# Two weight tiles of a decoder step, loaded through GpSimd's DMA queue instead of the sync engine's

## The chip, the cores and the metric

The kernel runs on one core of a Trainium2 chip. The metric is the device time of one execution in microseconds (us). Before the change it is 993.26 us, the median of three runs (993.08 to 993.61).

The engines are named as the profile names them: PE is TensorE (PEld its weight loads), DVE is VectorE, ACT is ScalarE, POOL is GpSimd, and SP is the sync engine, which only waits and issues DMAs (SPq is its queue). q1 is the queue of the DMAs that SP issues, q0 that of the DMAs that POOL issues.

## The reference

One inference step of a two-layer decoder trunk. A prompt of 256 positions and 8 samples of one position each (each with 256 cached positions) go through the same weights, 264 rows of width 1024 together. Each layer applies two token mixers to the same input, sparse attention with a compressed, a selected and a window branch, and gated linear attention; it merges them by gates, projects, normalizes, and applies a squared-ReLU MLP. The part that the change touches is the compression of blocks of keys and values for the first branch:

```python
def compress_blocks(rows, pe, w1, w2):
    B, T, G, dh = rows.shape
    nc = (T - CMP_LEN) // CMP_STRIDE + 1
    idx = jnp.arange(nc)[:, None] * CMP_STRIDE + jnp.arange(CMP_LEN)[None, :]
    blk = rows[:, idx] + pe[None, None, :, None, :]
    blk = blk.transpose(0, 1, 3, 2, 4).reshape(B, nc, G, CMP_LEN * dh)
    return jax.nn.gelu(blk @ w1) @ w2
...
    k_cmp = compress_blocks(full[:, :, 0], p['cmp_k_pe'], p['cmp_k_w1'], p['cmp_k_w2'])
    v_cmp = compress_blocks(full[:, :, 1], p['cmp_v_pe'], p['cmp_v_w1'], p['cmp_v_w2'])
```

`w1` is 2048 x 128 in fp32, 1 MB, once for keys and once for values. For a sample, `full` is the cached rows, read through a page table, with the new row behind them.

## The kernel before

Everything is fp32 in memory; large products are split into a high and a low part and run as three matmuls (lines 742 to 744). Activations lie transposed: 128 channels on the partitions, 264 rows along the free dimension.

**Weights.** A layer reads 61 weight tiles of 1 MB in a fixed order, through a ring of four buffers `wt` (RING, line 105). Tile t takes buffer t mod 4 and is loaded when tile t - 4 has been used: `load` (line 474) makes SP wait for that, then issues the DMAs; `tile_used` (line 439) names the semaphore and value that tell it, `landed` (line 573) those that tell that a tile has arrived. The order that matters here is: tiles 5 to 8 (T_GLA, eight gate chunks `gla0` to `gla7`, two to a tile), tiles 9 and 10 (T_GR, chunks `gr0` to `gr3`), tile 11 (the key compression's `w1`, T_CMP) and tile 12 (the value compression's), then tile 13 on (T_MG). Tile 11 takes the place of tile 7, free after `gla5`; tile 12 takes that of tile 8, free after `gla7`.

**The loop over samples.** On TensorE, sample s waits for its cached rows, transposes eight blocks of 128 x 128 of them (`pairs` and `keys`, line 688), scores sample s - 1 (line 849) and runs gate chunk 4 + s, whose 24 matmuls follow: `gla5` in sample 1, `gla7` in sample 3, `gr1` in sample 5. TensorE executes in the order in which this is written. After the loop come the two compressions, `hidden(0)` and `hidden(1)`: 32 matmuls each with tile 11 or 12 (line 891), and at their end two small ones with a sum that POOL makes.

**SP's queue** (the function that begins at line 457) is one list in program order, with waits in between. `cached(s)` issues one sample's rows: two pages of 256 KB into one of three staging buffers, 64 partitions each (line 496), and two window loads of 128 KB (lines 498 and 499). From s = 3 on it first waits until `keys` of sample s - 3 have been copied out of PSUM by DVE (line 1869) and its values by ACT (line 1390). The written order is: samples 0 to 2, tile 9, sample 3, tile 10, sample 4, tile 11, samples 5 and 6, tile 12, sample 7, tile 13.

**POOL's queue** (line 579 on) loads small weights, the norm vectors and the state of the linear attention (1 MB, line 619), waits until the new rows have been transposed, issues six stores of them (lines 625 to 631), and then waits for tile 11. With tile 11, and then with tile 12, it makes a weighted sum over position embeddings, 15 instructions each (lines 641 and 644). Then it copies the gates (line 647), copies the window cache (line 648), and works on two gate chunks' low parts and on the sums for the norms.

Of the kernel before, what the change touches and what calls it, by code (L numbers as in the profile page):

```python
# [103 lines left out]
def build(nc, A, O):  # L104
    RING = 4
    TILES = 61
    T_Q, T_KV, T_GLA, T_GR, T_CMP, T_MG, T_UP, T_OUT, T_M1, T_M2 = 0, 2, 5, 9, 11, 13, 21, 25, 29, 45
# [16 lines left out]
    def slot_of(l, t):  # L124

        return (l * TILES + t) % RING

    def gate_tile(e):

        return T_GLA + e // 2 if e < 12 else T_MG + (e - 12) // 2  # L130
# [18 lines left out]
    with ExitStack() as ctx:  # L149
        def sb(name, shape, dt=F32):  # L150
            return ctx.enter_context(nc.sbuf_tensor(name, shape, dt))
# [4 lines left out]
        def sem(name):  # L156
            return ctx.enter_context(nc.semaphore(name))
# [12 lines left out]
        wt = [sb(f"wt{i}", [128, 2048]) for i in range(RING)]  # L170
# [168 lines left out]
        par_in = Steps(sem("par_in"), 16 * 4)  # L339
        cache_in = [Steps(sem(f"cache_in{i}"), 16 * 3 * len(range(i, NS, 3))) for i in range(3)]  # L340
        mixers_done = Steps(sem("mixers_done"), 1)
        val_in = Steps(sem("val_in"), 16 * NS)
        val_copied = Steps(sem("val_copied"), NS)
        state_in = Steps(sem("state_in"), 64)
# [94 lines left out]
        def tile_used(l, p):  # L439

            if T_CMP <= p < T_CMP + 2:
                return ob.ready, ob.filled(l, ("hidk", "hidv")[p - T_CMP])
            if p >= T_M2:
                cg, kg = (p - T_M2) // 4, (p - T_M2) % 4
                if kg < 3:
                    return m2_part.sem, m2_part.at(l, 3 * cg + kg + 1)
                return acc.ready, acc.filled(l, f"m2_{2 * cg + 1}")
            if p < T_KV or T_M1 <= p < T_M1 + 2:
                bk, name = folds[1 if p < T_KV else 0][2 * (p - (T_Q if p < T_KV else T_M1)) + 1]
                return bk.ready, bk.filled(l, name)  # L450
            name = (f"kv{2 * (p - T_KV) + 1}" if p < T_GLA
                    else f"gla{2 * (p - T_GLA) + 1}" if p < T_GR else f"gr{2 * (p - T_GR) + 1}" if p < T_CMP
                    else f"mg{2 * (p - T_MG) + 1}" if p < T_UP else f"up{4 * (p - T_UP) + 3}" if p < T_OUT
                    else f"out{2 * (p - T_OUT) + 1}" if p < T_M1 else f"m1_{2 * (p - T_M1) + 1}")
            return acc.ready, acc.filled(l, name)
# [3 lines left out]
        def _(sp):  # L459
# [5 lines left out]
            for l in range(LAYERS):  # L465
                wl = lambda name: A[name][bass.ds(l, 1)].rearrange("a k n -> (a k) n")
# [7 lines left out]
                def load(t, parts):  # L474
                    if l * TILES + t >= RING:
                        free, v = tile_used(*divmod(l * TILES + t - RING, TILES))
                        sp.wait_ge(free, v)
                    for i, (dst, src) in enumerate(parts):
                        ins = sp.dma_start(dst, src)
                        ins.then_inc(w_landed[slot_of(l, t)], 16)  # L480
# [7 lines left out]
                def cached(s):  # L488

                    if s >= 3:  # L490
                        sp.wait_ge(val_copied.sem, val_copied.at(l, s - 2))
                        sp.wait_ge(tb.done, tb.emptied(l, f"keys{s - 3}"))
                    for pg in range(2):
                        page = sp.value_load(ptab[0:1, 2 * s + pg:2 * s + pg + 1], min_val=0, max_val=A["cache_nsa_kv"].shape[0] - 1)
                        src = A["cache_nsa_kv"][bass.ds(page, 1), bass.ds(l, 1)].rearrange("a b (i r) j g d -> (a b i) r (j g d)", r=2)
                        sp.dma_start(stg[s % 3][64 * pg:64 * pg + 64, :, :], src).then_inc(cache_in[s % 3].sem, 16)  # L496
                    win = A["cache_win_kv"][s, bass.ds(l, 1)].rearrange("a (i r) j g d -> (a i) r (j g d)", r=2)
                    sp.dma_start(stw[:, s % 3, :, :], win[:, :, 0:128]).then_inc(cache_in[s % 3].sem, 16)
                    sp.dma_start(Vs[:, 1, s, :, :], win[:, :, 128:256]).then_inc(val_in.sem, 16)

                for i in range(2):

                    dst = wt[slot_of(l, T_Q + i)][:, :].rearrange("p (k c g n) -> p k c g n", k=KD, c=2, g=2)
# [5 lines left out]
                        sp.dma_start(ptab[:, :], A["page_table"].rearrange("(a s) n -> a (s n)", a=1)).then_inc(table_in, 16)  # L509
                    cols(T_KV + i, w_in, OFF_KV + i * 256)  # L510

                def cmp_w1(i):
                    dst = wt[slot_of(l, T_CMP + i)][:, :].rearrange("p (k n) -> p k n", k=16)
                    src = wl(("cmp_k_w1", "cmp_v_w1")[i]).rearrange("(k p) n -> p k n", p=128)
                    load(T_CMP + i, [(dst[:, 8 * a:8 * a + 8, :], src[:, 8 * a:8 * a + 8, :]) for a in range(2)])

                def swap(n):

                    if n < 2:
                        sp.wait_ge(q_in.sem, q_in.at(l, 2 * n + 2))  # L520
                        dst, src = qS[:, 2 * n:2 * n + 2, :], qT[:, 2 * n:2 * n + 2, :]
                    else:
                        sp.wait_ge(acc.done, acc.emptied(l, f"kv{2 * n - 2}"))
                        dst, src = qS[:, n + 2, :], kvT[:, 2 * n - 2, :]
                    for h in range(2):
                        a, b = 64 * h, 64 * h + 32
                        sp.dma_start(dst[a:a + 32], src[b:b + 32]).then_inc(swap_in[n].sem, 16)
                        sp.dma_start(dst[b:b + 32], src[a:a + 32]).then_inc(swap_in[n].sem, 16)
# [11 lines left out]
                cached(3)  # L540
                cols(T_GR + 1, w_in, OFF_GR + 256)
                cached(4)
                cmp_w1(0)
                cached(5)
                cached(6)
                cmp_w1(1)
                cached(7)
                cols(T_MG, w_in, OFF_MG)
                for i in range(1, 8):
# [18 lines left out]
            sp.wait_ge(y_out, 48)  # L568


        parts_of = {**{T_Q + i: 4 for i in range(2)}, **{T_CMP + i: 2 for i in range(2)}, **{T_UP + i: 3 for i in range(4)}}

        def landed(l, t):

            return w_landed[slot_of(l, t)], sum(16 * parts_of.get(x % TILES, 1) for x in range(l * TILES + t + 1)
                                                if x % RING == slot_of(l, t))

# [2 lines left out]
        def _(pool):  # L580
# [16 lines left out]
            for l in range(LAYERS):  # L597
# [26 lines left out]
                for g in range(2):  # L624
# [5 lines left out]
                               kvtok[0:NS, 2, 0:512]).then_inc(stored, 16)  # L630
                pool.dma_start(O["win_kv_sample"][:, bass.ds(l, 1), PAST - 1].rearrange("s a j g d -> (s a) (j g d)"),
                               kvtok[0:NS, 2, 512:768]).then_inc(stored, 16)

                for j in range(2):
                    pool.wait_ge(*landed(l, T_CMP + j))
# [14 lines left out]
                for e in (14, 15):  # L650
                    pool.wait_ge(gate_hi_d.sem, gate_hi_d.at(l, e + 1))
                    t, cols = gate_tile(e), slice(128 * (e % 2), 128 * (e % 2) + 128)
# [29 lines left out]
        def _(pe):  # L682
# [20 lines left out]
            for l in range(LAYERS):  # L703
# [20 lines left out]
                def tile_in(t):  # L724
                    pe.wait_ge(*landed(l, t))
                    r = wt[slot_of(l, t)][:, :].rearrange("p (k n) -> p k n", k=KD)
                    return lambda k, n: r[:, k, n * 128:n * 128 + 128]
# [1616 lines left out]
```

## Time and profile before

| | |
|---|---|
| median of three runs | 993.26 us |
| the profiled execution | 996.09 us |
| its span, first to last instruction | 994.1 us |
| mean granted clock of TensorE | 0.976 of full speed |
| PE, PEld, DVE, ACT, POOL busy | 94%, 87%, 68%, 50%, 14% |
| DMA through q1 (SP) | 145.08 MB in 157730 packets |
| DMA through q0 (POOL) | 10.83 MB in 3200 packets |

The profile is of one execution, so times within it are set against its own 996.09 us. Busy shares are means over the whole span. The timeline of an engine lists instructions in order, with the idle time before an instruction in brackets and what ended it. The times of a layer repeat: layer 0's loop over samples runs from about 70 to 117 us, layer 1's from about 552 to 598 us. DMA rows say how many packets a queue moved in a stretch, how many MB, and what share of the 16 DMA engines' time they took; since packets overlap in an engine, shares can add to more than 100%.

### The profile page before, as it was taken

To read this page: it belongs to the slowest core of one execution; us is meant where nothing else is said; L and a number is where in the kernel's file an instruction comes from. 1 tells how busy PE (TensorE), PEld (TensorE's weight loads), DVE (VectorE), ACT (ScalarE), POOL (GpSimd) and SP (SyncE) were. 2 spreads that over 40 slices of the span, in tenths; PEclk is the share of its full clock that TensorE was granted. 3 is DMA by queue.
4 is the path that set the end of the run, shared out by engine and by line. 5 is a ranking of instruction groups with operands and counts; after the bars stand their busy time and mean duration, and the time that the engine had idled before them with its cause. 6 is when DMAs were issued, how large, how long until landed. Compare 5 with 4: busy or idle time off the path is not lost.

```text
span 994.1 us, 18765 instructions
## 1 busy us (share of the span) xinstructions
PE 930.5 (94%) x7523; PEld 864.8 (87%) x7523; DVE 677.2 (68%) x1304; ACT 498.0 (50%) x993; POOL 139.0 (14%) x202
## 2 busy tenths in 40 slices
PE   4998998989899999999999989999879999999996
PEld 4987787877799999999998878887769999999995
DVE  5666677777588886644487766776868789664444
ACT  5433335454556776534455324555455667653342
POOL 5011720000104000001140172100010400000110
PEclk9999999999999999999999999899999999999998
DMA  9878661232355555554787885322235555555531
GB/s 234 255 216 215 164 212 44 86 85 71 105 164 158 176 182 171 188 193 171 176 216 221 241 199 191 107 79 55 81 91 170 170 160 180 170 190 191 171 128 44
DMA packets 161016, 157.11 MB, mean 158 GB/s; under 512 B 21794, under 2 KB 155778, under 8 KB 160866
## 3 DMA queue, kind: packets, MB, share of 16 engines
q1 hardware_dynamic: 157730, 145.08, 49.9%
q0 software_dynamic: 3200, 10.83, 3.9%
q8 instruction: 60, 0.98, 0.4%
q14 instruction: 26, 0.21, 0.1%
HBM read 149.21 MB, written 9.24 MB: 159 GB/s over the span
## 4 chain that ended last, share of the span: by engine, by line
PE 70%; DVE 17%; SPq 3%; issue 3%; ACT 3%; DMA 3%; POOL 0%; DVEq 0%; ACTq 0%; POOLq 0%
PE acc L742 17%; PE acc L743 17%; PE acc L744 16%; PE o L891 3%; DVE wlo L1683 2%; PE tr L688 2%; PE acc L719 2%; DVE wlo L1755 2%; DVE st L1959 1%; DMA PS<-in_cache_win_kv 1%; SPq L496 1%; PE sc L949 1%; PE acc L758 1%; PE acc L760 1%; PE acc L759 1%
## 5 line engine op out<-in xcount | busy, mean ns | idle before, releaser
L1683 DVE TENSOR_TENSOR wlo<-wt,whi 128x1024 fp32r<-128x1024 f32 x176 | 209.7, 1227 | 94.1 <-ACT whi L1252 92.7
L1252 ACT ACTIVATE whi<-wt 128x1024 fp32r<-128x1024 f32 x176 | 177.1, 1048 | 86.9 <-PE acc L744 76.4
L742 PE MATMUL acc<-big_parts,whi 128*128 128x264 f32 x704 | 200.7, 285 | 1.1 <-DVE wlo L1683 0.7
L743 PE MATMUL acc<-big_parts,whi 128*128 128x264 f32 x704 | 199.6, 284 | 0.0
L744 PE MATMUL acc<-big_parts,wlo 128*128 128x264 f32 x704 | 199.4, 283 | 0.0
L744 PE MATMUL acc<-x_parts,wlo 128*128 128x264 f32 x528 | 153.9, 291 | 0.0
L742 PEld LDWEIGHTS acc<-big_parts,whi 128*128 128x128 f32 x704 | 132.6, 188 | 2.4 <-DVE wlo L1683 1.5
L743 PEld LDWEIGHTS acc<-big_parts,whi 128*128 128x128 f32 x704 | 132.6, 188 | 0.1
L744 PEld LDWEIGHTS acc<-big_parts,wlo 128*128 128x128 f32 x704 | 132.1, 188 | 0.0
L742 PE MATMUL acc<-h_parts,whi 128*128 128x264 f32 x416 | 118.2, 284 | 0.4 <-ACT onT L1309 0.4
L743 PE MATMUL acc<-h_parts,whi 128*128 128x264 f32 x416 | 117.8, 283 | 0.0
L744 PE MATMUL acc<-h_parts,wlo 128*128 128x264 f32 x416 | 117.8, 283 | 0.0
L742 PE MATMUL acc<-x_parts,h_parts 128*128 128x264 f32 x352 | 108.6, 308 | 4.3 <-DVE wlo L1755 4.3
L744 PEld LDWEIGHTS acc<-x_parts,wlo 128*128 128x128 f32 x528 | 103.9, 197 | 0.0
L743 PE MATMUL acc<-x_parts,h_parts 128*128 128x264 f32 x352 | 103.7, 295 | 0.0
L742 PEld LDWEIGHTS acc<-x_parts,h_parts 128*128 128x128 f32 x352 | 70.3, 200 | 13.0 <-issue 7.3
L1341 ACT ACTIVATE h_parts<-wt 128x1024 fp32r<-128x1024 f32 x44 | 46.3, 1051 | 67.0 <-PE acc L744 64.2
L742 PEld LDWEIGHTS acc<-h_parts,whi 128*128 128x128 f32 x416 | 78.3, 188 | 0.8 <-issue 0.8
L743 PEld LDWEIGHTS acc<-h_parts,whi 128*128 128x128 f32 x416 | 78.4, 188 | 0.0
L744 PEld LDWEIGHTS acc<-h_parts,wlo 128*128 128x128 f32 x416 | 78.0, 187 | 0.0
L743 PEld LDWEIGHTS acc<-x_parts,h_parts 128*128 128x128 f32 x352 | 70.4, 200 | 0.1
L1755 DVE TENSOR_TENSOR wlo<-wt,h_parts 128x1024 fp32r<-128x1024 f32 x40 | 49.7, 1247 | 9.5 <-ACT h_parts L1341 9.0
(394 smaller groups left out, 1815.1 us busy)
## 6 DMA issues: line engine op xcount, KB each, us to landing
wt<-in_mlp_w SPq DMA_DIRECT2D x64, 1024.0 KB, 5.4
wt<-in_w_in SPq DMA_DIRECT2D x34, 1024.0 KB, 6.2
wt<-in_w_out SPq DMA_DIRECT2D x8, 1024.0 KB, 5.2
BIG<-in_cache_nsa_kv SPq DMA_DIRECT2D x24, 256.0 KB, 3.9
wt<-in_w_in SPq DMA_DIRECT2D x16, 256.0 KB, 4.9
wt<-in_w_nsa_up SPq DMA_DIRECT2D x16, 256.0 KB, 4.1
wt<-in_w_gla_up SPq DMA_DIRECT2D x8, 512.0 KB, 5.1
out_win_kv_sample<-in_cache_win_kv POOLq DMA_DIRECT2D x2, 2040.0 KB, 13.1
```

The costliest lines, as they stand in the source:

```text
L496: sp.dma_start(stg[s % 3][64 * pg:64 * pg + 64, :, :], src).then_inc(cache_in[s % 3].sem, 16)
L688: return nc.tensor.transpose(out, in_, cst[p0:p0 + np_, C_ID + p0:C_ID + p0 + np_])
L719: ins = mm(bank[0:m, 0:NT], w(k, n), mv(k), start=(first and k == 0), stop=(last and k == kn - 1))
L742: mm(bank[:, 0:NT], w[0](k0 + k, n), hi(k0 + k), start=(first and k == 0), stop=False)
L743: mm(bank[:, 0:NT], w[0](k0 + k, n), lo(k0 + k), start=False, stop=False)
L744: ins = mm(bank[:, 0:NT], w[1](k0 + k, n), hi(k0 + k), start=False, stop=(last and k == kn - 1))
L758: mm(o, w[0](k, n), hi(k), start=(k == 0), stop=False)
L891: mm(b[:, 0:270], wk, rows, start=(lp == 0), stop=(lp == 15))
L1252: A_(whi[hi_buf(t)][:, 4 * a:4 * a + 4, :], wt[slot_of(l, t)][:, 1024 * a:1024 * a + 1024].rearrange("p (k n) -> p k n", k=4), ACT.Copy).t ...
L1341: A_(gate_hi(e), wt[slot_of(l, t)][:, :].rearrange("p (k n) -> p k n", k=KD)[:, :, 128 * n:128 * n + 128], ACT.Copy).then_inc(gate_hi_d.se ...
L1683: V.tensor_tensor(wlo[slot_of(l, t)][:, 4 * a:4 * a + 4, :], wt[slot_of(l, t)][:, 1024 * a:1024 * a + 1024].rearrange("p (k n) -> p k n", ...
L1755: V.tensor_tensor(wlo[slot_of(l, t)][:, :, cols], wt[slot_of(l, t)][:, :].rearrange("p (k n) -> p k n", k=KD)[:, :, cols], gate_hi(e), ALU ...
```

## The change

SP's function loses `cmp_w1` and its two calls. POOL issues the same four DMAs a layer, after its stores of rows and before the sums, each pair behind the wait that SP had for the same buffer. The arrival of these tiles is told by two semaphores of their own, `cmp_in`, and the buffers' counters no longer count them.

```diff
@@ -339,6 +339,7 @@
         par_in = Steps(sem("par_in"), 16 * 4)
         cache_in = [Steps(sem(f"cache_in{i}"), 16 * 3 * len(range(i, NS, 3))) for i in range(3)]
         mixers_done = Steps(sem("mixers_done"), 1)
+        cmp_in = [Steps(sem(f"cmp_in{i}"), 32) for i in range(2)]
         val_in = Steps(sem("val_in"), 16 * NS)
         val_copied = Steps(sem("val_copied"), NS)
         state_in = Steps(sem("state_in"), 64)
@@ -509,11 +510,6 @@
                         sp.dma_start(ptab[:, :], A["page_table"].rearrange("(a s) n -> a (s n)", a=1)).then_inc(table_in, 16)
                     cols(T_KV + i, w_in, OFF_KV + i * 256)
 
-                def cmp_w1(i):
-                    dst = wt[slot_of(l, T_CMP + i)][:, :].rearrange("p (k n) -> p k n", k=16)
-                    src = wl(("cmp_k_w1", "cmp_v_w1")[i]).rearrange("(k p) n -> p k n", p=128)
-                    load(T_CMP + i, [(dst[:, 8 * a:8 * a + 8, :], src[:, 8 * a:8 * a + 8, :]) for a in range(2)])
-
                 def swap(n):
 
                     if n < 2:
@@ -540,10 +536,8 @@
                 cached(3)
                 cols(T_GR + 1, w_in, OFF_GR + 256)
                 cached(4)
-                cmp_w1(0)
                 cached(5)
                 cached(6)
-                cmp_w1(1)
                 cached(7)
                 cols(T_MG, w_in, OFF_MG)
                 for i in range(1, 8):
@@ -568,10 +562,12 @@
             sp.wait_ge(y_out, 48)
 
 
-        parts_of = {**{T_Q + i: 4 for i in range(2)}, **{T_CMP + i: 2 for i in range(2)}, **{T_UP + i: 3 for i in range(4)}}
+        parts_of = {**{T_Q + i: 4 for i in range(2)}, **{T_CMP + i: 0 for i in range(2)}, **{T_UP + i: 3 for i in range(4)}}
 
         def landed(l, t):
 
+            if T_CMP <= t < T_CMP + 2:
+                return cmp_in[t - T_CMP].sem, cmp_in[t - T_CMP].at(l, 32)
             return w_landed[slot_of(l, t)], sum(16 * parts_of.get(x % TILES, 1) for x in range(l * TILES + t + 1)
                                                 if x % RING == slot_of(l, t))
 
@@ -630,6 +626,13 @@
                                kvtok[0:NS, 2, 0:512]).then_inc(stored, 16)
                 pool.dma_start(O["win_kv_sample"][:, bass.ds(l, 1), PAST - 1].rearrange("s a j g d -> (s a) (j g d)"),
                                kvtok[0:NS, 2, 512:768]).then_inc(stored, 16)
+
+                for j in range(2):
+                    dst = wt[slot_of(l, T_CMP + j)][:, :].rearrange("p (k n) -> p k n", k=16)
+                    src = A[("cmp_k_w1", "cmp_v_w1")[j]][bass.ds(l, 1)].rearrange("a (k p) n -> p (a k) n", p=128)
+                    pool.wait_ge(*tile_used(l, T_CMP + j - RING))
+                    for a in range(2):
+                        pool.dma_start(dst[:, 8 * a:8 * a + 8, :], src[:, 8 * a:8 * a + 8, :]).then_inc(cmp_in[j].sem, 16)
 
                 for j in range(2):
```

## Rows read from the trace of the kernel before

**Rows 1.** The page, part 1: engine, busy us, share of the span, instructions.

```profile
PE 930.5 (94%) x7523; PEld 864.8 (87%) x7523; DVE 677.2 (68%) x1304; ACT 498.0 (50%) x993; POOL 139.0 (14%) x202
```

**Rows 2.** TensorE's timeline, sample starts: start, us, instruction [idle before <-releaser].

```profile
79.76 0.82 PE L688 MATMUL tr<-cst,mgT 128*128 128x128 f32 x6
...
84.76 0.82 PE L688 MATMUL tr<-cst,BIG 128*128 128x128 f32 x6
...
91.00 0.87 PE L688 MATMUL tr<-cst,BIG 128*128 128x128 f32 x6 [1.08 <-DMA PS<-in_cache_win_kv]
...
98.48 0.94 PE L688 MATMUL tr<-cst,mgT 128*128 128x128 f32 x6 [2.28 <-DMA PS<-in_cache_win_kv]
...
110.45 0.88 PE L688 MATMUL tr<-cst,BIG 128*128 128x128 f32 x6 [0.18 <-DMA PS<-in_cache_win_kv]
...
571.79 0.82 PE L688 MATMUL tr<-cst,BIG 128*128 128x128 f32 x6
...
579.70 0.88 PE L688 MATMUL tr<-cst,mgT 128*128 128x128 f32 x6 [2.77 <-DMA PS<-in_cache_win_kv]
...
591.31 0.87 PE L688 MATMUL tr<-cst,BIG 128*128 128x128 f32 x6
```

**Rows 3.** Windows by sample: length; busy us of engines; granted clock, DMA, GB/s.

```profile
98.48:105.11 6.63, 6.62 (x37) 5.14 (x38) 4.10 (x7) 0.40 (x1) 6.00 (x9) 0.74 1.04 251
...
586.33:591.31 4.98, 4.98 (x39) 4.26 (x37) 4.19 (x7) 2.03 (x4) 4.59 (x7) 1.00 0.96 260
```

**Rows 4.** SP's queue in order of time: start, us of issuing, DMAs.

```profile
79.06 0.60 SPq L479 DMA_DIRECT2D wt<-in_w_in  x1
...
80.52 1.92 SPq L496 DMA_DIRECT2D BIG<-in_cache_nsa_kv  x2
...
82.47 0.60 SPq L498 DMA_DIRECT2D PS<-in_cache_win_kv  x1
...
83.80 3.81 SPq L479 DMA_DIRECT2D wt<-in_cmp_k_w  x2
...
88.42 4.02 SPq L496 DMA_DIRECT2D mgT<-in_cache_nsa_kv  x2
...
564.38 0.61 SPq L498 DMA_DIRECT2D PS<-in_cache_win_kv  x1
```

**Rows 5.** DMA issues in 82.4 to 82.8, then 564.3 to 564.8: KB, us to landing.

```profile
PS<-in_cache_win_kv SPq DMA_DIRECT2D x1, 128.0 KB, 8.5
...
PS<-in_cache_win_kv SPq DMA_DIRECT2D x1, 128.0 KB, 6.8
```

**Rows 6.** DVE's timeline: sample 2's keys copied out, layer 0.

```profile
83.55 0.69 DVE L1869 COPY PT<-tr 128x512 f32<-128x512 f32 x1
```

**Rows 7.** POOL's timeline, layer 0, with its DMA issues.

```profile
8.83 0.95 POOL L603 DMA_DIRECT2D wsm<-in_w_in  x1 [4.09 <-issue]
...
69.88 0.54 POOL L631 DMA_DIRECT2D out_win_kv_sample<-BIG  x1
...
96.02 0.61 POOL L641 TENSOR_TENSOR xla<-wt,lv 128x256 f32<-128x256 f32 x1 [25.60 <-DMA wt<-in_cmp_k_w]
```

**Rows 8.** DMA queues, 22.0 to 22.5 us: packets, MB, share of 16 engines.

```profile
q0 software_dynamic: 22, 0.09, 89.0%
...
q1 hardware_dynamic: 21, 0.02, 26.7%
```

**Rows 9.** DMA queues, 82 to 83 us: a gate tile alone.

```profile
q1 hardware_dynamic: 368, 0.36, 108.2%
```

**Rows 10.** DMA queues, 73 to 74 us: POOL's stores beside a gate tile.

```profile
q0 software_dynamic: 77, 0.25, 61.5%
...
q1 hardware_dynamic: 155, 0.16, 44.6%
```

**Rows 11.** DMA queues, 85 to 86 us: pages of the cache.

```profile
q1 hardware_dynamic: 87, 0.21, 103.0%
```

**Rows 12.** DMA queues, 570 to 571 us: the key-weight tile on SP's queue.

```profile
q1 hardware_dynamic: 576, 0.29, 120.0%
```


## The prediction

> **What bounds the kernel now.** I read the page's engine row first: TensorE is busy for 94% of the span [rows 1], so only stretches where it stands idle, and what follows on them, can move with a change of loads. The change touches one place, which both layers pass: the loop over the eight samples, where TensorE transposes sample s's cached rows, scores the sample before and runs one gate chunk. So next I read TensorE's timeline for the starts of the samples, to see which of them are held and by what [rows 2]. Sample 2 starts at 79.76 and sample 3 at 84.76: 5.00 us for a sample that is not held. Sample 4 starts at 91.00, held 1.08 by a cached window load. Sample 5 starts at 98.48, held 2.28 by the next one. Sample 7 starts at 110.45. Unheld it would start at 84.76 + 4 x 5.00 = 104.76, so layer 0 loses 5.69 us here. Layer 1 has its sample 4 on time at 571.79, its sample 5 at 579.70 after 2.77 idle, and sample 7 at 591.31.
>
> The windows by sample show a second part of the price [rows 3]: the sample that follows the long hold takes 6.63 us, at a granted clock of 0.74 in the mean (that is, partly at 1.2 GHz), against 4.98 at full clock. So a hold of 2.28 or 2.77 costs 6.63 - 4.98 = 1.65 more behind it; the hold of 1.08 was not followed by one. In layer 1 the unheld sample 7 would start at 571.79 + 3 x 4.98 = 586.73, so 4.58 is lost there. Together 10.27 us is all that this loop can give back.
>
> The third view is SP's queue [rows 4]. Its order is: second tile of the gate columns, 79.06; sample 4's rows; key-weight tile, 83.80; sample 5's rows. The two issues of the key-weight tile take SP 3.81 us, and the two pages of sample 5 behind it 4.02, where sample 4's two pages took 1.92: SP is held up at issuing. The landing times [rows 5] tie this to TensorE: sample 4's window rows, issued at 82.47, land 8.5 us later, at 90.97, just when sample 4 starts. In layer 1 they are issued at 564.38 and land at 571.18, 0.6 before they are wanted.
>
> **The change part by part.**
> *SP loses four issues a layer.* In layer 0 it is free for sample 5 at 83.80 instead of after 83.80 + 3.81 = 87.61. It then waits for sample 2's keys to be copied out, which DVE ends at 83.55 + 0.69 = 84.24 [rows 6]. So sample 5's loads start some 3.4 us sooner, and no weight tile holds SP up within them.
>
> *POOL gains two waits and four issues a layer.* Its stores of rows end at 69.88 + 0.54 = 70.42, and until 96.02 it only waits for the key-weight tile [rows 7]. The added waits fall into that idle time: the first ends with gate chunk 5, when sample 2 starts at 79.76 (TensorE runs in order), the second with gate chunk 7, at the start of sample 4 if that is not held, 89.76. Each issue has 128 x 8 runs; the small-weights load with as many runs took POOL 0.95. So the key tile is issued from 79.8 to 81.7, the value tile from 89.8 to 91.7. Behind the second wait are queued the 30 weight sums and the small copy of the gates; the sums now start near 91.7 instead of 96.02, so nobody waits longer for them. Cost: nothing, covered by 25.60 us of idle POOL. Without that cover it would be 4 x 0.95 = 3.8 a layer.
>
> *The transfers change places.* This is the term that decides. The key tile was behind sample 4's rows in SP's queue; now it flows from about 81 beside the gate tile issued at 79.06 and ahead of sample 4's rows. No row shows a weight tile on POOL's queue, so I bound how much later sample 4's rows land. Below: 0, when all of it fits into time that SP's queue leaves; a gain I exclude, since those rows had only the gate tile ahead of them before. Above: POOL's state load, also in runs of 512 B, beside a weight tile [rows 8]. In half a microsecond POOL's queue passed 22 packets with 0.09 MB and SP's 21 with 0.02 MB: packets by turns, but POOL's are four times as large. At 0.18 MB a microsecond the tile's 1.05 MB needs 5.8 us, in which SP's queue passes 5.8 x 0.04 = 0.23 MB, worth 0.6 us at the 0.36 MB a microsecond of a gate tile alone [rows 9]; the delay is 5.2. Between: POOL's stores of 128 partitions beside a weight tile [rows 10], 0.25 + 0.16 = 0.41 MB a microsecond in sum, so 1.05 / 0.41 = 2.6. I take 2.6. The state load fills 64 partitions at a time, and SP's own loads of 64-partition pages are slow too, 0.21 MB a microsecond at a full share [rows 11]; the weight tile fills all 128, as the stores do. On SP's queue it passed at 0.29 MB a microsecond [rows 12], 3.6 us, inside the bounds.
>
> The page "DMA: Bandwidth & Descriptors" of the Trainium skill (section Queues, rings and completion order) says that each DMA engine takes turns among the queues by whole packets, and rows 8 agree: 22 against 21. It speaks against this change: larger packets on POOL's queue would let the weights overtake the cached rows. The same page of the Trainium skill (section Issuing engines are not separate DMA queues) says that issuing from another engine saves the sequencer's issue time alone, and that this is small beside the transfer; rows 4 have 3.81 us of it, off TensorE's path, and by that rule the sum would stay close to 993.
>
> *Sum, layer 0.* Sample 4's rows land at 90.97 + 2.6 = 93.57. TensorE wants them at 89.76, is held 3.8 us, longer than both holds that were followed by a low clock, so I add 1.65. Sample 5 is then due at 93.57 + 5.00 + 1.65 = 100.2. Its rows landed at 98.48 before; the value tile ahead of them adds 2.6, the earlier issue takes off 3.4: 97.7, in time. Sample 7: 93.57 + 3 x 5.00 + 1.65 = 110.22 against 110.45, 0.2 gained. What is late next is sample 7's own load, which held it 0.18 before [rows 2]: the same bytes lie ahead of it, issued no later, so I add nothing for it.
> *Sum, layer 1.* 571.18 + 2.6 = 573.78, held 2.0; this is between the hold of 1.08 and that of 2.28, and I charge the 1.65. Sample 7: 573.78 + 3 x 4.98 + 1.65 = 590.37 against 591.31, 0.9 gained (2.6 if the clock stays up).
> Together 1.2 us. What follows the loop on TensorE has no idle that an earlier start would run into, so it carries through. The profiled execution took 996.09 (span 994.1), 2.83 above the median of the runs; I take 1.2 off the median: 992.1. A measurement of this kernel can tell about 0.2% from no change, 2.0 us, so this is no change.
>
> **The rivals.**
> *The rows are hardly held.* The delay stays at 1 us or less, because the transfers mix even better than in rows 10 and SP, no longer held up, keeps its queue full. Then layer 0's sample 4 starts at 92.0 and its sample 7 at 107.0, 3.5 sooner; layer 1's at 572.2 and 587.1, 4.2 sooner: 985.6. For it: SP's lost time in rows 4, and the weights are wanted late, so that any order that feeds the samples helps. Against it: the weights now start before sample 4's rows, not after, and sample 7's load, with the same bytes ahead of it, would have to land 3.4 us sooner than it did.
> *The weights overtake at the state load's rate.* Slower: the delay is 5.2. Layer 0: 96.17 + 16.65 = 112.82, 2.4 later; layer 1: 576.38 + 16.59 = 592.97, 1.7 later; 4.1 together, 997.4. It decides from a delay of about 3.2, where the two layers cancel. For it: rows 8, the one load by POOL in runs of 512 B, and in layer 0 the value tile, issued from 89.8, can still catch the last of sample 4's rows. Against it: 128 partitions instead of 64.
> *The move does not happen in time.* POOL could issue later than SP did only if it were busy at 79.8; rows 7 show it idle from 70.42. I give this 0.02.
>
> **How the numbers follow.** Chances: the forecast 0.40, hardly held 0.33, overtaken 0.25, the rest 0.02. Faster by over 0.2% takes the second case and the 0.05 of the first in which layer 1's clock stays up: 0.38. Slower takes the third case and the rest: 0.27. The first case's remainder is within 0.2%: 0.35. Bounds: a delay of 0 gives 110.45 - 106.0 = 4.45 and 591.31 - 586.73 = 4.58, so 984.2; overtaking gives 997.4. The range leaves out the tip of the fast end and reaches a little past the slow one: 985.2 to 997.8. The forecast's own range, delays of 1.9 to 3.3, is 990.7 to 993.5.
>
> **What would show it.** Right: the key tile issued by POOL near 79.8 and, two samples before 571.79, 561.8; SP's sample 5 loads from about 84.2; sample 4 held for 3 to 4.5 us in layer 0 and about 2 in layer 1; no hold at sample 5; sample 7 near 110 and 590. If sample 4 starts before 92, the transfers mix better than I think; if after 95, the weights overtake. Wrong altogether: a hold at samples 6 or 7, or a wait of TensorE for the weights or their sums.

## The result, and the profile after

The changed kernel takes 999.84 us in the median of five runs (998.12 to 1002.43), against 993.61 for the kernel before beside it (993.08 to 995.59): a ratio of 1.0052, 95% interval 1.0036 to 1.0068. It is slower by half a per cent. 992.1 was predicted with a range to 997.8, and slower had a chance of 0.27. The profiled execution took 998.89 us.

The page's engine row, in the form of [rows 1]:

```profile
PE 929.3 (93%) x7523; PEld 864.4 (87%) x7523; DVE 678.1 (68%) x1304; ACT 498.1 (50%) x993; POOL 147.7 (15%) x210
```

POOL has eight instructions more, TensorE the same number and no more busy time than in [rows 1]. What grew is TensorE's idle time. Its sample starts answer to [rows 2] (start, us, instruction, idle before); the idle time before a sample is called its hold:

```profile
80.30 0.82 PE L691 MATMUL tr<-cst,mgT 128*128 128x128 f32 x6
...
95.62 1.54 PE L691 MATMUL tr<-cst,BIG 128*128 128x128 f32 x6 [5.17 <-DMA PS<-in_cache_win_kv]
...
102.73 0.82 PE L691 MATMUL tr<-cst,mgT 128*128 128x128 f32 x6
...
112.97 0.82 PE L691 MATMUL tr<-cst,BIG 128*128 128x128 f32 x6
...
577.12 0.87 PE L691 MATMUL tr<-cst,BIG 128*128 128x128 f32 x6 [4.14 <-DMA PS<-in_cache_win_kv]
...
593.81 0.82 PE L691 MATMUL tr<-cst,BIG 128*128 128x128 f32 x6
```

One hold a layer, at sample 4, in place of holds of 1.08 and 2.28 at samples 4 and 5 in layer 0 and 2.77 at sample 5 in layer 1. Sample 5 (102.73) is held no more, as was forecast, but sample 4 starts after 95, which the prediction had named as the sign that the weights overtake. The sample behind each hold runs at a low clock, as in [rows 3] (length, busy us of the engines, granted clock, DMA share, GB/s):

```profile
95.62:102.73 7.11, 7.11 (x36) 5.62 (x37) 4.22 (x7) 0.40 (x1) 6.41 (x10) 0.68 1.05 215
...
577.12:583.72 6.60, 6.60 (x36) 5.17 (x37) 4.66 (x7) 0.40 (x1) 5.97 (x9) 0.74 1.07 227
```

The loop is best measured whole, from sample 2 to the first product of the compression. The same windows of after, then of before:

```profile
80.30:119.78 39.48, 34.28 (x228) 28.12 (x227) 23.79 (x45) 11.77 (x23) 26.17 (x34) 0.91 0.84 195
562.83:600.63 37.80, 33.66 (x229) 27.66 (x228) 24.14 (x44) 11.77 (x23) 25.39 (x33) 0.95 0.83 203
```

```profile
79.76:117.33 37.57, 34.02 (x229) 27.64 (x228) 23.21 (x44) 11.77 (x23) 19.24 (x27) 0.95 0.87 205
561.80:598.18 36.38, 33.61 (x229) 27.59 (x227) 23.60 (x44) 11.77 (x23) 19.38 (x27) 0.95 0.85 211
```

77.28 us against 73.95: 3.33 more. What is left of the span is 997.0 - 77.28 = 919.7 after and 994.1 - 73.95 = 920.2 before, so between these two executions the whole difference lies in the two loops.

Why sample 4 waits is seen at its window rows. SP's queue (start, us of issuing) and the landings of the issues at 82.90 and 565.37 (KB, us to landing), which answer to [rows 4] and 5:

```profile
82.90 0.83 SPq L499 DMA_DIRECT2D PS<-in_cache_win_kv  x1
...
85.56 1.79 SPq L497 DMA_DIRECT2D mgT<-in_cache_nsa_kv  x2
```

```profile
PS<-in_cache_win_kv SPq DMA_DIRECT2D x1, 128.0 KB, 12.7
...
PS<-in_cache_win_kv SPq DMA_DIRECT2D x1, 128.0 KB, 11.7
```

They were issued as before but took 12.7 and 11.7 us instead of 8.5 and 6.8: 4.2 and 4.9 more. POOL's part ([rows 7]) is:

```profile
80.76 1.84 POOL L635 DMA_DIRECT2D wt<-in_cmp_k_w  x2 [9.80 <-PE acc L747]
90.98 1.76 POOL L635 DMA_DIRECT2D wt<-in_cmp_v_w  x2 [8.38 <-PE acc L747]
92.84 0.64 POOL L644 TENSOR_TENSOR xla<-wt,lv 128x256 f32<-128x256 f32 x1
```

The key tile's packets flow from 84 to 92. The queues in 88 to 89 and 89 to 90 us (packets, MB, share of 16 engines):

```profile
q1 hardware_dynamic: 34, 0.12, 50.1%
q0 software_dynamic: 34, 0.11, 56.3%
...
q0 software_dynamic: 41, 0.17, 70.4%
q1 hardware_dynamic: 41, 0.07, 26.6%
```

34 packets against 34, 41 against 41; in 86 to 87 it was 39 of POOL's against 32, in 87 to 88 39 against 38. From the issue of the gate tile ahead of sample 4's rows until these have landed, the queues move (after, 79.60 to 95.60; then before, 79.06 to 90.97):

```profile
q1 hardware_dynamic: 2841, 2.97, 76.9%
q0 software_dynamic: 288, 1.05, 26.1%
```

```profile
q1 hardware_dynamic: 4179, 3.22, 105.5%
```

The whole key tile is through by then, and together it is 4.02 MB instead of 3.22. In the page's table of queues, POOL's queue has 4352 packets and 15.03 MB, where it had 3200 and 10.83: 1152 packets more for 4.2 MB, 3.6 KB each. SP's queue lost 157730 - 149410 = 8320 packets with the same bytes, 0.5 KB each. The runs of 512 B of `w1` are one packet each on SP's queue, and on POOL's they go in packets of mostly 4 KB.

### The profile page after: what moved, and what is told of

It is laid out like the page before. It is cut to its first block, busy times and chain, and to the rows that moved or that the text cites. A ratio compares the mean times of both kernels' runs of the same rounds, so it can differ in the third digit from the quotient of the medians.

```text
span 997.0 us, 18765 instructions
## 1 busy us (share of the span) xinstructions
PE 929.3 (93%) x7523; PEld 864.4 (87%) x7523; DVE 678.1 (68%) x1304; ACT 498.1 (50%) x993; POOL 147.7 (15%) x210
## 3 DMA queue, kind: packets, MB, share of 16 engines
q1 hardware_dynamic: 149410, 140.89, 47.6%
q0 software_dynamic: 4352, 15.03, 5.7%
## 4 chain that ended last, share of the span: by engine, by line
PE 72%; DVE 16%; DMA 4%; issue 3%; ACT 3%; SPq 2%; POOL 0%; DVEq 0%; ACTq 0%; POOLq 0%
PE acc L745 17%; PE acc L746 17%; PE acc L747 17%; PE o L894 3%; PE tr L691 3%; DMA PS<-in_cache_win_kv 2%; DVE wlo L1686 2%; PE acc L722 2%; DVE wlo L1758 2%; DVE st L1962 1%; PE sc L852 1%; PE sc L952 1%; PE acc L761 1%; PE acc L763 1%; PE acc L762 1%
```

## The experiments

The theory after the result was: on POOL's queue the tile moves in large packets, takes turns packet by packet with SP's queue, and so passes ahead of the cached rows that lie in it. Its rivals: the early start alone does it, whatever the queue; POOL's queue has a price of its own; or SP's hold-up at issuing is what counts. Every kernel ran beside the kernel before on the same chip. The column "loops" is the sum of the two windows above in the profiled execution, "rest" its span less the loops. TensorE's holds at sample 4 are in layer 0 and 1. The first four kernels were one set of runs, the 4 KB packets, "POOL behind the rows" and the two "one sample later" a second, the two repeats and "key behind sample 6" a third, the last kernel a fourth.

| kernel | median us | ratio, 95% interval | held at 4 | loops | rest |
|---|---|---|---|---|---|
| before again | 995.06 | 0.999 (0.9973 to 1.0006) | 0.75, 0 | 74.28 | 920.9 |
| key tile alone by POOL | 999.30 | 1.0039 (1.0024 to 1.0054) | 4.87, 3.67 | 75.62 | 921.0 |
| value tile alone by POOL | 1003.39 | 1.0081 (1.006 to 1.0102) | 0, 0 | 79.72 | 920.0 |
| both by ACT, 512 B packets | 991.37 | 0.9966 (0.9949 to 0.9982) | 2.61, 1.05 | 69.08 | 920.2 |
| both by ACT, 4 KB packets | 998.71 | 1.0022 (1.0004 to 1.0039) | 4.92, 3.71 | 77.10 | 918.8 |
| the same again | 999.19 | 1.0051 (1.0035 to 1.0067) | 2.81, 3.66 | 73.60 | 921.2 |
| the change again | 999.95 | 1.0056 (1.0038 to 1.0074) | 5.51, 4.96 | 77.88 | 919.8 |
| POOL behind the rows | 995.42 | 0.9982 (0.9964 to 0.9999) | 1.06, 0 | 74.38 | 919.1 |
| SP, one sample later | 992.29 | 0.9956 (0.9937 to 0.9974) | 0, 0.41 | 67.53 | 920.1 |
| ACT, one sample later | 990.97 | 0.9938 (0.992 to 0.9955) | 1.92, 0 | 69.60 | 920.0 |
| SP, key behind sample 6 | 987.77 | 0.993 (0.9906 to 0.9954) | 0.29, 0.96 | 66.00 | 920.0 |
| the change, sample 5 waits | 997.48 | 1.0024 (1.0009 to 1.004) | 2.51, 2.61 | 76.13 | 919.8 |

The rest is 918.8 to 921.2 in all twelve, while the loops run from 66.0 to 79.7. So the loops are where these kernels differ. A single execution is a rough measure of its kernel, as the two runs in 4 KB packets show (77.10 and 73.60); the medians decide. Between sets the medians have their limit too: the kernel in 4 KB packets has 1.0022 in one set and 1.0051 in another, so a difference of 0.3% between rows of different sets decides nothing.

**The kernel before, once more.** No edit.

> The kernel before, unchanged, for a second profile: the first one's execution was 2.8 us above the median of its runs, so its holds may be longer than usual. If the loop's holds vary from run to run, this profile has other holds at samples 4 and 5 than 1.08 and 2.28 (layer 0), 0 and 2.77 (layer 1), and a span nearer 991. If they are fixed, the same holds within 0.3 us and the 2.8 us lie elsewhere. The time is that of before within 0.2%.

995.06, no difference. The span is 995.2, not nearer 991, and its loops are 74.28 us (73.95 in the first trace). Sample 5 is held in layer 0 by

```profile
100.34 1.47 PE L688 MATMUL tr<-cst,mgT 128*128 128x128 f32 x6 [3.42 <-DMA PS<-in_cache_win_kv]
```

where [rows 2] had 2.28, and sample 4 by 0.75 instead of 1.08. The kernel before ranged from 992.34 to 999.34 in the 29 runs beside it. Both profiled executions are above the middle: 996.09, and 997.30 here.

**One tile at a time.** Two kernels, each with one tile on POOL's queue and the other in its old place on SP's:

```diff
-                for j in range(2):
+                for j in (0,):     # the other kernel: (1,)
                     dst = wt[slot_of(l, T_CMP + j)][:, :].rearrange("p (k n) -> p k n", k=16)
```

> Only the key tile is moved to POOL's queue, the value tile stays in SP's at its old place. Theory 1 (the key tile overtakes sample 4's rows): this alone has the whole loss: sample 4 is held 4 to 5.5 us in both layers, samples 5 to 7 hardly, time 4 to 7 us above before. Theory 2 (the loss comes from the value tile, or from two tiles in POOL's slower queue together): sample 4 held under 2, time within 2 us of before.

> Only the value tile is moved to POOL's queue, the key tile stays in SP's at its old place. Theory 1: sample 4 is held as before (0 to 1.5), and the value tile, issued when gate chunk 7 ends, overtakes sample 5's rows instead: sample 5 held 3 to 6, time 0 to 4 above before. Theory 2: no longer hold at sample 4 or 5 than before if the key tile is at fault for another reason, or the whole loss of 5 us if the value tile is.

The key tile alone holds sample 4 as the change does, and loses nearly as much (1.0039 against 1.0052):

```profile
94.89 1.54 PE L697 MATMUL tr<-cst,BIG 128*128 128x128 f32 x6 [4.87 <-DMA PS<-in_cache_win_kv]
...
575.98 1.54 PE L697 MATMUL tr<-cst,BIG 128*128 128x128 f32 x6 [3.67 <-DMA PS<-in_cache_win_kv]
```

The value tile alone is worse: 8.1 us above before, where 0 to 4 was expected, and clearly more than the key tile alone. (Its 1.0081 against 1.0052 for both together is between two sets.) Its longest hold, 8.61 where 3 to 6 was expected, is at sample 5 of layer 0. The rows are that hold, SP's queue there, and the queues in 95 to 96 us:

```profile
103.89 1.54 PE L697 MATMUL tr<-cst,mgT 128*128 128x128 f32 x6 [8.61 <-DMA PS<-in_cache_win_kv]
```

```profile
86.71 4.84 SPq L497 DMA_DIRECT2D mgT<-in_cache_nsa_kv  x2
91.59 0.60 SPq L499 DMA_DIRECT2D PS<-in_cache_win_kv  x1
```

```profile
q0 software_dynamic: 53, 0.20, 89.8%
q1 hardware_dynamic: 11, 0.04, 16.2%
```

With the key tile still on SP's queue, sample 5's pages are held up at issuing (4.84) and its window rows issued at 91.59. By then POOL has issued the value tile (90.30), and in the stretch shown POOL's queue moves 0.20 MB to 0.04 of SP's. In the change the same rows are issued at 87.39, and sample 5 is not held. So the two moves don't add up (1.0039 and 1.0081 alone, 1.0052 together): what a tile costs depends on which rows lie in SP's queue when its packets come.

**Another queue at the same points.** ACT issues the tiles after the same gate chunks, with the same access patterns:

```diff
                         evac(f"gla{4 + s}", glT[:, 4 + s, :])
+                        if s in (1, 3):
+                            j = s // 2
...
+                            act.wait_ge(*tile_used(l, T_CMP + j - RING))
+                            for a in range(2):
+                                act.dma_start(dst[:, 8 * a:8 * a + 8, :], src[:, 8 * a:8 * a + 8, :]).then_inc(cmp_in[j].sem, 16)
```

> Both tiles are issued from ACT's queue, at the same points (after gate chunks 5 and 7), so they are as early as from POOL and beside SP's queue, but go in packets of 512 B as SP's do, not 4 KB. Theory 1a (queues take turns by packets, and POOL's packets are large): sample 4's rows with their 4 KB pages are delayed by 0 to 2 us, held 0 to 2.5, time 990 to 996. Theory 1b (what is issued early takes its share of bytes from any queue): the hold at sample 4 is 4 to 5 as from POOL, time 998 to 1001.

It is faster than the kernel before, though ACT issues the key tile at 80.24, where POOL did at 80.76. The hold at sample 4, and what the queues move from the gate tile's issue to the landing (79.32 to 92.75):

```profile
92.77 1.54 PE L685 MATMUL tr<-cst,BIG 128*128 128x128 f32 x6 [2.61 <-DMA PS<-in_cache_win_kv]
```

```profile
q1 hardware_dynamic: 2387, 2.44, 70.6%
q10 hardware_dynamic: 1993, 1.01, 39.0%
```

In 86 to 87 us, beside pages, the queues have

```profile
q10 hardware_dynamic: 218, 0.11, 67.8%
q1 hardware_dynamic: 31, 0.10, 52.5%
```

So neither the early start nor the freed SP is the loss by itself. And nearly the whole tile (1.01 of 1.05 MB) has passed ahead of sample 4's last rows here too, in packets of 512 B. What is less is SP's own queue: 2.44 MB instead of 2.97. That doesn't fit the theory, by which only the weights are in the way.

**The packets' size alone.** The same kernel with one edit to the source's order, so that each partition's share of a half tile is 4 KB that lie together:

```diff
-                            src = A[("cmp_k_w1", "cmp_v_w1")[j]][bass.ds(l, 1)].rearrange("a (k p) n -> p (a k) n", p=128)
+                            src = A[("cmp_k_w1", "cmp_v_w1")[j]][bass.ds(l, 1)].rearrange("a (p k) n -> p (a k) n", p=128)
```

> The two tiles from ACT's hardware queue, after the same gate chunks as POOL's, but each partition's rows taken from 4 KB that lie together, so that the packets have 4 KB as POOL's have. (This puts the rows of w1 in another order, so the two compressions compute something else.) If the size of the packets decides, the tiles now pass ahead of the cached rows as they do from POOL: sample 4 held 4 to 5 us in layer 0 and 3 to 4 in layer 1 (with the tiles in 512 B packets from ACT it was 2.61 and 1.05), and the time 4 to 6 us above the kernel before, 998 to 1001. If the loss belongs to POOL's queue itself, the time stays with that of the ACT run in 512 B packets, 3 to 4 us below the kernel before, or lower, since larger packets move the same megabyte in less time.

The gain of 0.34% becomes a loss. Sample 4's hold, and the queues over the like stretch (79.14 to 94.93):

```profile
94.93 1.34 PE L685 MATMUL tr<-cst,BIG 128*128 128x128 f32 x6 [4.92 <-DMA PS<-in_cache_win_kv]
```

```profile
q1 hardware_dynamic: 2534, 2.74, 79.5%
q10 hardware_dynamic: 288, 1.05, 22.0%
```

The tile is 288 packets, as on POOL's queue, and SP's queue moves 2.74 MB before sample 4's rows are complete. Since 1.0022 lay below the change's 1.0052, this kernel and the change ran again side by side.

> The changed kernel once more, beside the run in 4 KB packets from ACT on the same chip. Expected 4 to 7 us above the kernel before; sample 4 held 4 to 5.5 us in layer 0 and 3 to 4.5 in layer 1; the two stretches from sample 2 to the first compression about 77 us together.

> The tiles in 4 KB packets from ACT's queue once more (rows of w1 in another order, so the compressions compute something else). If the size of the packets is all that made POOL's queue slow, the time and the holds are those of the changed kernel within 0.2%. If POOL's queue has a price of its own, this kernel is below it by more than that, while the holds at sample 4 stay alike.

1.0056 and 1.0051: no difference clear of the noise between POOL's queue and ACT's once the packets have one size. The holds of the one profiled execution each were not alike, though like holds were expected: 5.51 and 4.96 from POOL's queue, 2.81 and 3.66 from ACT's; the latter is of an execution below its kernel's median. A part of the hold that is POOL's own is not excluded by them, but it does not show in the times.

**What the tile stands ahead of.** First POOL again, but behind the rows of sample 4 (and of 5):

```diff
                     pool.wait_ge(*tile_used(l, T_CMP + j - RING))
+                    pool.wait_ge(cache_in[(4, 5)[j] % 3].sem, cache_in[(4, 5)[j] % 3].at(l, 96))
```

> As the change, but POOL waits for sample 4's cached rows to have landed before it issues the key tile, and for sample 5's before the value tile. If POOL's packets pass ahead of whatever rows lie in SP's queue at that time, sample 4 is held by under 1 us, and sample 5 (layer 0) takes the hold, 4 to 8 us, sample 6 perhaps another; the time stays 3 to 9 us above the kernel before. If it is the early issue alone that loses, this kernel is 3 to 6 us below the kernel before, as the same tiles from ACT were.

The hold at sample 4 fell to 1.06 as expected; the hold expected at sample 5 did not come. Its rows, issued from 85.24, had landed by 94.75, when POOL issued the value tile behind them. The hold came later: 2.08 at sample 7 in layer 0 (the idle before the instruction at 108.45), 1.00 and 2.66 at samples 6 and 7 in layer 1. In 99 to 100 us POOL's queue had

```profile
q0 software_dynamic: 74, 0.28, 98.2%
q1 hardware_dynamic: 11, 0.00, 2.2%
```

with sample 7's pages issued at 96.52. The large packets pass ahead here too, but of rows that are due later: 0.9982 instead of 1.0052. Neither branch of the expectation had this time, 0.6 us below the kernel before.

Then SP's queue alone, each tile one sample later in the written order, and the ACT kernel (512 B packets) with each tile issued later:

```diff
                 cached(4)
-                cmp_w1(0)
                 cached(5)
+                cmp_w1(0)
                 cached(6)
-                cmp_w1(1)
                 cached(7)
+                cmp_w1(1)
```

```diff
-                        if s in (1, 3):
-                            j = s // 2
+                        if s == 2:      # the value tile at s == 4
+                            j = 0
```

> All on SP's queue as before, but each tile one sample later in the written order: samples 4 and 5, key tile, samples 6 and 7, value tile. If what a tile stands ahead of decides, samples 4 and 5 are held by under 1 us in both layers, sample 6 may be held by 1 to 2 us behind the key tile, and the time is 3 to 7 us below the kernel before. If SP being held up at issuing decides, sample 6 is held as sample 5 was before (2 to 3.5 us) and the time is within 2 us of the kernel before.

> The two tiles from ACT's queue in 512 B packets as in the run before, each one sample later or so (key tile after gate chunk 6, value tile after gr0). If the hold is the tile in flight while cached rows are, at the rate that the packets' sizes give, sample 4 is no longer held by more than 1 us, sample 5 by 0 to 2, and the time is at or 1 to 3 us below that of the earlier ACT run (4 below the kernel before). If the tiles' arrival matters instead, TensorE or POOL waits for them after the loop, and the time is above it.

Both are faster, 0.9956 and 0.9938. On SP's queue the issuing is held up as before, now at sample 6, but the hold that follows is short:

```profile
90.58 3.60 SPq L496 DMA_DIRECT2D BIG<-in_cache_nsa_kv  x2
```

```profile
101.39 0.87 PE L688 MATMUL tr<-cst,BIG 128*128 128x128 f32 x6 [1.39 <-DMA PS<-in_cache_win_kv]
```

So the hold-up at issuing (3.60 us) is no loss by itself; it costs what the rows are late. In the ACT kernel I expected under 1 us at sample 4 and found 1.92 in layer 0: issued at 85.07, the key tile still meets sample 4's last rows.

**The best order found.** All on SP's queue, the key tile behind sample 6, the value tile behind sample 7:

```diff
                 cached(4)
-                cmp_w1(0)
                 cached(5)
                 cached(6)
-                cmp_w1(1)
+                cmp_w1(0)
                 cached(7)
+                cmp_w1(1)
```

> All on SP's queue, order: samples 4, 5 and 6, key tile, sample 7, value tile. If a tile costs by what stands behind it, sample 6 is no longer held by 1.4 to 1.5 us as with the key tile ahead of it, sample 7 by 0 to 2, and the two stretches from sample 2 to the first compression together are 1 to 3 us shorter than the 67.5 us of the kernel with the tile ahead of sample 6, the time 4 to 7 us below the kernel before. If the bytes of the loop decide whatever their order, the hold only moves to sample 7 and the time stays within 1 us of that kernel.

987.77, a ratio of 0.993: the lowest of all, and clearly faster than before and after. Its interval overlaps those of 0.9956 and 0.9938, so which of the three is fastest is not settled. Its two loops:

```profile
80.67:112.93 32.26, 31.97 (x229) 26.80 (x228) 22.71 (x45) 11.67 (x23) 10.23 (x15) 1.00 1.01 239
555.69:589.43 33.74, 32.20 (x229) 26.81 (x228) 22.59 (x44) 11.04 (x23) 8.29 (x13) 1.00 1.05 228
```

The clock is full in both and PE is busy 31.97 of 32.26 us in layer 0. Against the change's 39.48 and 34.28, that is 5.20 - 0.29 = 4.9 of idle and 2.3 of work at the low clock in layer 0. Holds of 0.96 and 0.58 are left in layer 1.

**Whose bytes hold sample 4.** The 0.53 MB between 2.97 and 2.44 should be rows issued behind sample 4's: sample 5's, issued from 85.56 now that SP is free. The last kernel is the change with one wait more:

```diff
                 cached(4)
+                sp.wait_ge(cache_in[1].sem, cache_in[1].at(l, 96))
                 cached(5)
```

> The change, with one wait more on SP's queue: sample 5's loads are issued only when sample 4's rows have landed. In the change, between the issue of sample 4's window rows and their landing, the queues move the whole key tile (1.05 MB) and 2.17 MB through SP's queue; with the tiles in 512 B packets from ACT it was as much of the tile (1.01 MB) but 1.60 MB through SP's queue. If the 0.57 MB between them are sample 5's rows that get through before sample 4's last ones, sample 4 is now held 2.5 to 3.5 us instead of 5 in layer 0, SP's queue moves about 1.6 MB in that stretch, and sample 5 is held in turn, 3 to 6 us, since its loads start late. If the tile alone makes the hold, sample 4 stays held by 4.5 to 5.5. The time says little here: sample 5's hold comes on top, 1000 to 1006 us either way.

(Its 2.17 and 1.60 MB were counted from 82.9 and 82.6. In the second kernel the window rows were issued only at 83.40, so stretches from the gate tile's issue are the better measure, and are the ones shown here.)

Sample 4 is held 2.51 and 2.61 us, where the change had 5.17 and 4.14, and now sample 5 is held too (layer 0, then sample 4 in layer 1), by 2.87 and in layer 1 by 1.90, less than the 3 to 6 expected:

```profile
93.19 0.88 PE L692 MATMUL tr<-cst,BIG 128*128 128x128 f32 x6 [2.51 <-DMA PS<-in_cache_win_kv]
...
101.26 0.87 PE L692 MATMUL tr<-cst,mgT 128*128 128x128 f32 x6 [2.87 <-DMA PS<-in_cache_win_kv]
...
574.48 0.88 PE L692 MATMUL tr<-cst,BIG 128*128 128x128 f32 x6 [2.61 <-DMA PS<-in_cache_win_kv]
```

```profile
q1 hardware_dynamic: 2345, 2.27, 61.2%
q0 software_dynamic: 305, 1.12, 38.2%
```

In the stretch from the gate tile's issue, 79.83 to 93.19, SP's queue now moves 2.27 MB: the gate tile, what was left of sample 3's rows, and sample 4's, since nothing behind these has been issued. The 2.97 MB of the change thus held 0.70 MB of sample 5's, and the 3.22 of the kernel before 0.95 that lay behind sample 4's rows. The sizes of the packets say what the 0.95 was; first the kernel before (79.06 to 90.97), then this one (79.83 to 93.19):

```profile
DMA packets 4180, 3.24 MB, mean 272 GB/s; under 512 B 152, under 2 KB 4002, under 8 KB 4179
DMA packets 2651, 3.40 MB, mean 255 GB/s; under 512 B 160, under 2 KB 2208, under 8 KB 2650
```

From 512 B to under 2 KB the kernel before has 4002 - 152 = 3850 packets, this one 2048. Of what lay behind sample 4's rows, only the key tile can be the other 1802: sample 5's window rows were issued at 92.48, after this stretch, and its pages go in packets of 4 KB. At 512 B each they are 0.92 MB. So before the change most of the key tile already passed ahead of sample 4's last rows, though SP issued it behind them; in layer 1 (561.05 to 571.18) it was 934 packets, 0.48 MB. In bytes, the change brought only 0.13 and 0.57 MB more of the tile ahead of sample 4, and 0.70 and 0.57 MB (2.84 - 2.27 in layer 1) of sample 5's rows.

So of the change's hold of 5.17 in layer 0 and 4.14 in layer 1, 2.7 and 1.5 went when sample 5's rows were kept back, which otherwise get through before the last of sample 4's, though they were issued behind them on the same queue; the rest remains with the tile alone. One execution of each is compared here, and the two in 4 KB packets from ACT differ nearly as much in layer 0. The bytes through the queue differ with the holds there too. By the MB on SP's queue over 2.27 in the like stretch of layer 0, the holds were: 0 MB, 2.51; 0.17 (ACT, 512 B), 2.61; 0.29 and 0.47 (ACT, 4 KB, second and first run), 2.81 and 4.92; 0.70 and 0.87 (the change, first and second run), 5.17 and 5.51; and 0.80 (key tile alone by POOL), 4.87.

I had the time too high: 997.48, though sample 5's loads begin only at 94.05. Whether it is less than the change takes is not settled, since 1.0024 and the change's 1.0052 and 1.0056 are of different sets.

What stays open is why this happens with the tile in 4 KB packets and hardly in 512 B ones (2.44 - 2.27 = 0.17 MB). The profile gives a queue's packets as a share of 16 DMA engines; if these fell behind each other unevenly, a later load could overtake on some of them. No view here tells the engines apart, so this is a guess that no run shows.

## Why the prediction was wrong

*The decisive term was too small.* The step that failed is the delay of sample 4's rows. "I take 2.6" was said, as 1.05 / 0.41; from issue to landing they took 4.2 us more in layer 0 and 4.9 in layer 1. Both numbers in the term were off.

The bytes: the sum took it that "those rows had only the gate tile ahead of them before" and that the tile alone would come ahead of them. But 0.92 and 0.48 MB of the tile had passed ahead of them in the trace of before, so the move added 0.13 and 0.57 MB of it, and 0.70 and 0.57 MB of sample 5's rows that were not in the sum. The rate: 0.41 MB a microsecond was read in a single microsecond [rows 10]. Over the whole stretch to sample 4's rows it was 4.02 MB in 16.0 us, 0.25, and in the kernel before 3.22 in 11.9, 0.27.

In time, with sample 5's loads kept back, the window rows took 93.19 - 83.29 = 9.9 us in layer 0 and 574.48 - 564.36 = 10.1 in layer 1, against 8.5 and 6.8: 1.4 and 3.3, on the mean 2.35. That this is near 2.6 is chance, since the bytes and the rate behind it were others. What was missing is the second part, 12.7 - 9.9 = 2.8 and 11.7 - 10.1 = 1.6. It came from a step that I had booked as a gain alone: *SP loses four issues*, so sample 5's loads start sooner. They did, in 1.79 us from 85.56 (84.24 was said, in the time of the trace before), and sample 5 was not held, as said. In the kernel before, while SP was held up, sample 4's rows had nothing behind them but the tile.

*The rival that came true in time.* With "the weights overtake at the state load's rate" sample 7 was to start at 112.82 and 592.97. It starts at 112.97 and 593.81; less the 0.54 and 1.03 us by which sample 2 is later than in the trace of before, at 112.4 and 592.8. That its delay of 5.2 was close to 4.2 and 4.9 owes something to chance, since it too counted the tile alone. The size of the packets does decide, as that rival said: 4 KB or 512 B on ACT's queue is loss or gain. That the weights overtake was not new, though; what came with the large packets is that more of sample 5's rows did too. The trace agrees with the rule of turns by whole packets, from the Trainium skill's page "DMA: Bandwidth & Descriptors" (section Queues, rings and completion order), where both queues have packets of up to 4 KB: 34 against 34. With 512 B packets on ACT's queue the counts were not even, 218 against 31, though the bytes nearly were, 0.11 and 0.10 MB; so there the counts do not show turns by the profile's packets. The section Issuing engines are not separate DMA queues of the same page of the Trainium skill, read as the prediction read it, would have left the time at the median of before; the measurement differs and decides: 1.0052 from POOL's queue, 0.9966 from ACT's.

*The base was off too.* The forecast missed by 999.84 - 992.1 = 7.7 us. The loops explain 4.5 of it: they were to shrink by 1.2 and grew by 3.33. Nearly all of the rest comes from setting one execution against a median. The times of the profiled executions grew by 998.89 - 996.09 = 2.80, but the medians of these runs by 6.23, since the profiled execution of before lay 996.09 - 993.61 = 2.48 above the median and that of after 0.95 below. The working took what it found in an execution 2.83 above its median and subtracted it from the median, as if a shorter execution had as much to give back. If the loops took the whole distance, they would be about 71 us at the median and not 74 (an estimate: 993.26, less 2 outside the span, less a rest of 920). No run shows that they do: the two traced executions of the kernel before differ by 1.2 us, of which the loops have 0.33. The median itself moved as well: it was 994.07 to 996.04 for the kernel before in the later sets, against 993.26.

*POOL's issues cost nothing.* Right: 80.76 and 90.98 fall into its idle time, at 1.84 and 1.76 a pair (0.95 each was said), and the sums start at 92.84 instead of 96.02.

*The clock.* A hold was charged with 1.65 us. The samples behind took 7.11 and 6.60 against 4.98: 2.1 and 1.6, at a granted clock of 0.68 and 0.74. The longer hold had the larger price.

*Sample 7's load* was said to be in time, and was. The fastest rival, "the rows are hardly held", has its gain in the loops after all, but not by this move: it came when the weights were put further behind the rows on one queue.

## What to carry to other kernels

Before a load is moved to another queue, work out the size of its packets there and what lies in the other queues while it flows, the loads that start sooner because of the move among them: each can pass ahead of the one that is wanted now. Read from the sizes of the packets what passes ahead already, since the order of issue does not tell it. If a load's only fault is that it stands ahead of urgent ones, put it behind all of them in the same queue; here that was the best order found. And a hold read in one execution is worth what it is in the median one: compare that execution's time with the runs before spending it.

## What the runs showed of the hardware

- The same access pattern, runs of 512 B into 128 partitions, was 8320 packets on SP's queue and on ACT's, and 1152 on POOL's, for 4.19 MB.
- Loads issued in order on one queue did not pass in order. In the change 0.70 MB of sample 5's rows were through before the last of sample 4's; in the kernel before it was 0.95 MB, 0.92 of it the key tile by the count of its packets. With SP held back until sample 4's rows had landed, sample 4's hold in the profiled execution was 2.51 and 2.61 instead of 5.17 and 4.14.
- The time to landing followed the bytes of all queues in the stretch: 4.02 MB in 16.0 us in the change, 2.27 + 1.12 = 3.39 MB in 13.4 with sample 5 kept back, 2.44 + 1.01 = 3.45 MB in 13.4 with 512 B packets. That is 0.25 to 0.26 MB a microsecond in all three; in the kernel before it was 3.22 MB in 11.9, 0.27.
